# Long attention: scores taken 512 columns at a time, with the matmuls with V between a half's two score columns

## The edit

A unit now has 2 * NG * PIECES reductions, all of 512 columns; for the short sequence nothing changes in the counts. Each score matmul signals by itself and waits for the reduction of the same 512 columns of the half before. On TensorE the second 512 columns of a half's scores are issued behind the matmuls with V, and the first 512 ahead of them. VectorE's order of work across units is kept.

```diff
--- before.py
+++ after.py
@@ -1832,7 +1832,8 @@
     S = count * P
     W = min(S, 1024)
     NG = S // W
-    GP = 2 * NG + 2 * (NG - 1)
+    PIECES = W // 512
+    GP = 2 * NG * PIECES
     R = max(1, S // 1024)
     BR = count // R
     t0 = first * P
@@ -1871,11 +1872,8 @@
         def scores_of(g, m):
             return sc0[g % HD] if m == 0 else sc1[g % 2]
 
-        def pieces(k):
-            return [(k * W, W)] if k or NG == 1 else [(0, 512), (512, 512)]
-
         def reduced(g, k, piece, m):
-            return GP * g + (2 * piece if k == 0 else GP - 2) + m + 1
+            return GP * g + 2 * (PIECES * k + piece) + m + 1
 
         @block.sync
         def _(sp):
@@ -1890,7 +1888,7 @@
                 output.load(sp)
             for n in range(count):
                 if n + 2 < count:
-                    sp.wait_ge(s["sc_ready"], reduced(HD * n + HD - 1, NG - 1, 0, 1))
+                    sp.wait_ge(s["sc_ready"], reduced(HD * n + HD - 1, NG - 1, PIECES - 1, 1))
                     load_q(n + 2)
                 if following:
                     following.load(sp, n)
@@ -1932,7 +1930,7 @@
         @block.scalar
         def _(act):
             def exp(g, m):
-                act.wait_ge(s["red"], reduced(g, NG - 1, 0, m))
+                act.wait_ge(s["red"], reduced(g, NG - 1, PIECES - 1, m))
                 t = scores_of(g, m)
                 nc.scalar.activation(t[:, 0:S], t[:, 0:S], ACT.Exp, bias=nm[:, g % 2, m:m + 1], scale=-1.0,
                                      accum_out=rs[:, g % 2, m:m + 1]).then_inc(s["exp_done"], 1)
@@ -1988,18 +1986,16 @@
                         dve.wait_ge(s["wide1"], 8)
                     if g >= HD:
                         dve.wait_ge(s["tp_ready"], R * (g - HD + 1))
-                last = k == NG - 1
-                for i, (at, width) in enumerate(pieces(k)):
+                for i in range(PIECES):
+                    at, last = k * W + 512 * i, k == NG - 1 and i == PIECES - 1
                     for m in range(2):
                         dve.wait_ge(s["sc_ready"], reduced(g, k, i, m))
-                        if i:
-                            dve.wait_ge(s["red"], reduced(g, 0, i - 1, m))
-                        elif k:
-                            dve.wait_ge(s["red"], reduced(g, 0, 1, m))
-                        elif last and g >= 2:
+                        if k or i:
+                            dve.wait_ge(s["red"], reduced(g, k, i, m) - 2)
+                        elif g >= 2:
                             dve.wait_ge(s["exp_done"], 2 * (g - 2) + m + 1)
-                        nc.vector.tensor_tensor_reduce(out=scores_of(g, m)[:, at:at + width], in0=gb[m][:, at - k * W:at - k * W + width],
-                                                       in1=wide[:, away + at:away + at + width], scale=-SLOPES[h],
+                        nc.vector.tensor_tensor_reduce(out=scores_of(g, m)[:, at:at + 512], in0=gb[m][:, 512 * i:512 * i + 512],
+                                                       in1=wide[:, away + at:away + at + 512], scale=-SLOPES[h],
                                                        scalar=mx[:, g % 2, m:m + 1] if k or i else 3e38, op0=ALU.add, op1=ALU.min,
                                                        accum_out=(nm if last else mx)[:, g % 2, m:m + 1]).then_inc(s["red"], 1)
 
@@ -2054,23 +2050,21 @@
 
         @block.tensor
         def _(pe):
-            def scores(g, k):
+            def scores(g, k, first=0, past=PIECES):
                 n, h = g // HD, g % HD
-                if k == 0:
+                if k == 0 and first == 0:
                     if h == 0:
                         pe.wait_ge(s[f"q{n % 2}"], 16 * (n // 2) + 16)
                     if n == 0:
                         pe.wait_ge(s[f"k{h}"], 16)
-                for c in range(W // 512):
+                for c in range(first, past):
                     at = k * W + c * 512
                     for m, rows in enumerate((lower, upper)):
                         if k:
                             pe.wait_ge(s["red"], reduced(g, 0, c, m))
-                        elif c == 0 and g:
-                            pe.wait_ge(s["red"], reduced(g - 1, NG - 1, 0, m))
-                        last = nc.tensor.matmul(gb[m][:, c * 512:(c + 1) * 512], qz[n % 2][rows, h, :], kT[rows, h, at:at + 512], start=True, stop=True)
-                        if k == 0 or c == W // 512 - 1:
-                            last.then_inc(s["sc_ready"], 1)
+                        elif g:
+                            pe.wait_ge(s["red"], reduced(g - 1, NG - 1, c, m))
+                        nc.tensor.matmul(gb[m][:, c * 512:(c + 1) * 512], qz[n % 2][rows, h, :], kT[rows, h, at:at + 512], start=True, stop=True).then_inc(s["sc_ready"], 1)
 
             def turn(g, r):
                 if r == 0:
@@ -2109,15 +2103,21 @@
                 if output and n == count - 4 and h == 1:
                     pe.wait_ge(output.s["y_evac"], 2)
                 turn(g, 0)
+                if g + 2 < LAST and NG == 2:
+                    scores(g + 2, 1, 0, 1)
                 if g:
                     values(g - 1, 0)
                 if g + 2 < LAST and NG == 2:
-                    scores(g + 2, 1)
+                    scores(g + 2, 1, 1, 2)
                 if R == 2:
                     turn(g, 1)
+                    if g + 3 < LAST:
+                        scores(g + 3, 0, 0, 1)
                     if g:
                         values(g - 1, 1)
-                if g + 3 < LAST:
+                    if g + 3 < LAST:
+                        scores(g + 3, 0, 1, 2)
+                elif g + 3 < LAST:
                     scores(g + 3, 0)
                 if output and n == count - 4 and h == 0:
                     pe.wait_ge(s["tp_evac"], 2 * R * (g + 1))
```

## The computation

```python
def attend(args):                       # one block of 128 queries
    qb, q0 = args
    s = jnp.einsum('bqhmd,bkhmd->bhmqk', qb, k, preferred_element_type=f32)   # 4 heads, 2 maps m, d = 64
    dist = jnp.abs(qpos[:, None] - kpos[None, :]).astype(f32)
    s = s - slopes[None, :, None, None, None] * dist
    pr = jax.nn.softmax(s, axis=-1)
    att = pr[:, :, 0] - lam * pr[:, :, 1]
    return jnp.einsum('bhqk,bkhe->bqhe', att.astype(v.dtype), v)              # dv = 128
```

## Where the time went without the edit

| | |
|---|---|
| median of 3 runs | 3257.53 us |
| profiled execution, its own time | 3263.26 us |
| its span | 3261.5 us |
| PE busy | 3149.5 us (97%) |
| DVE busy | 2369.1 us (73%) |
| ACT busy | 1495.7 us (46%) |
| POOL busy | 802.0 us (25%) |
| mean granted clock of TensorE | 0.985 |
| L2071, score matmuls: busy | 322.5 us, x1088, 615 ns each |
| L2099, matmuls with V: busy | 298.9 us, x4352, 277 ns each |

### One profiled run, no edit

How to read it: one execution, slowest core, us unless ns; L and a number is a source line. 1 busy time by engine, 2 the same in 40 slices (tenths; PEclk the granted TensorE clock), 3 DMA queues, 4 the chain that set the end, 5 groups by cost and what they waited for, 6 DMA issues and landing times. The chain is left out here.

```text
span 3261.5 us, 62402 instructions
## 1 busy us (share of the span) xinstructions
PE 3149.5 (97%) x23985; PEld 2168.1 (66%) x23985; DVE 2369.1 (73%) x4110; ACT 1495.7 (46%) x3649; POOL 802.0 (25%) x987
## 2 busy tenths in 40 slices
PE   7999999999999999899999988899999989999998
PEld 6888787544444444799999977588888754444444
DVE  4676666599999995477777767788888978854444
ACT  4555555344444445244444433577777722212322
POOL 0333343300000000222222210344444432221221
PEclk9999999999999999899999998999999999999999
DMA  4444443822442332654444437300000065531121
GB/s 167 152 136 138 154 149 117 301 78 72 126 122 68 117 97 70 175 171 148 135 135 135 135 113 243 100 21 15 15 21 15 15 258 174 174 120 58 71 74 42
DMA packets 312278, 377.13 MB, mean 116 GB/s; under 512 B 121757, under 2 KB 233833, under 8 KB 309553
## 3 DMA queue, kind: packets, MB, share of 16 engines
q1 hardware_dynamic: 296832, 361.64, 34.4%
q10 hardware_dynamic: 15152, 11.50, 1.1%
HBM read 205.31 MB, written 167.77 MB: 114 GB/s over the span
## 5 line engine op out<-in xcount | busy, mean ns | idle before, releaser
L2071 PE MATMUL at_g<-at_kT,at_qz 64*128 64x512 f32 x1088 | 322.5, 615 | 15.2 <-PEq L44 8.1
L2099 PE MATMUL at_pb<-at_v,at_attT 64*128 64x128 f32 x4352 | 298.9, 277 | 3.4 <-ACT at_o L1953 1.9
L658 PE MATMUL cv_pj<-u_room,w 128*128 128x257 f32 x1248 | 280.1, 383 | 2.0 <-DVEq L491 1.1
L2099 PEld LDWEIGHTS at_pb<-at_v,at_attT 64*128 64x128 f32 x4352 | 279.0, 189 | 4.5 <-issue 4.2
L658 PEld LDWEIGHTS cv_pj<-u_room,w 128*128 128x128 f32 x1248 | 237.1, 191 | 46.6 <-issue 12.0
L1945 ACT COPY at_attT<-at_tb 128x512 f32<-128x512 f32 (+1 forms) x288 | 147.8, 568 | 149.4 <-PE at_tb L2085 149.3
L1080 PE MATMUL rs_tm<-w,rs_uT 128*128 128x512 f32 x480 | 207.7, 592 | 0.0
L2071 PEld LDWEIGHTS at_g<-at_kT,at_qz 64*128 64x128 f32 x1088 | 155.7, 191 | 67.9 <-issue 31.4
L1020 DVE TENSOR_TENSOR rs_tmp<-rs_tt,u_room 128x63 f32<-128x63 f32 (+20 forms) x189 | 169.7, 898 | 27.3 <-POOL rs_tt L907 21.6
L1080 PE MATMUL rs_tm<-w,x_pair 128*128 128x512 f32 x416 | 182.8, 599 | 6.7 <-PEq L44 6.7
L658 PE MATMUL cv_pj<-cv_uT,w 128*128 128x257 f32 x832 | 183.5, 379 | 0.0
(11 more groups left out here) (371 smaller groups left out, 7257.7 us busy)
## 6 DMA issues: line engine op xcount, KB each, us to landing
scratch_packs<-pack_room SPq DMA_DIRECT2D x19, 2048.0 KB, 6.7
pack_room<-scratch_packs SPq DMA_DIRECT2D x54, 640.0 KB, 4.1
un_pk<-scratch_packs SPq DMA_DIRECT2D x25, 640.0 KB, 4.1
w<-in_w_in_dram SPq DMA_DIRECT2D x6, 2048.0 KB, 14.4
scratch_gate<-rs_tok_out SPq DMA_DIRECT2D x40, 256.0 KB, 2.5
scratch_q_kT<-rs_qk_out SPq DMA_DIRECT2D x40, 256.0 KB, 4.7
scratch_local<-un_local_out SPq DMA_DIRECT2D x80, 128.0 KB, 1.9
at_v<-scratch_gate SPq DMA_DIRECT2D x20, 512.0 KB, 5.5
```

Of the source, the lines that this page charges most:

```text
L658: last = nc.tensor.matmul(pj[n % 3][0:r, 0:HALF], w[:, c, m * P:m * P + r], uT[b % 2][:, c, HALF * hf:HALF * hf + HALF], start=(c == 0), s ...
L2071: last = nc.tensor.matmul(gb[m][:, c * 512:(c + 1) * 512], qz[n % 2][rows, h, :], kT[rows, h, at:at + 512], start=True, stop=True)
L2099: last = nc.tensor.matmul(pb[i][:, 0:P], attT[g % 2][rows, c, :], v[rows, c, h * P:(h + 1) * P], start=(c == 0), stop=(c == count - 1))
```

## Timing with the edit

Change in run time: +1.1%.

The changed kernel takes 3293.67 us (median of 4 runs, 3290.98 to 3297.48) against 3257.28 us of the kernel before (median of 4 runs). The ratio is 1.0112, with a 95% interval from 1.0096 to 1.0127: slower by 36.4 us. The profiled execution took 3297.48 us, its span is 3295.7 us, and the mean granted clock is 0.986 (0.985 before), so the clock is not the cause.

The account below looks back on a forecast made before the run. The prediction took TensorE to set the pace before and a ring of 8.95 us per unit to bind after; 24 us over some 47 units plus 17 us in the last 16 gave 41 us, so 3298 us, between 3272 and 3318 us.

Parts of the forecast that it names:

- a ring of 8.95 us: Second attention phase, once per unit: evacuation, four reductions, combination, two reductions, second score matmul, values product; 8.95 us with handovers.
- VectorE idle ahead of the evacuation: Second attention phase: VectorE will idle ahead of its evacuation of the values product (L2021) and cannot use that time.
- VectorE's members: VectorE's steps in the ring: evacuation 0.35 us, four 512-column reductions 2.68, combination 1.75, two more reductions 1.4.
- the score matmul and the product with V: TensorE's steps in the ring: second score matmul, an estimated 0.5 us, and values product, 2.18 us.
- the 0.5 us that the forecast rests on: Second attention phase: the ring's 8.95 us is 0.5 us more per unit than the unit takes now.
- The last units: Last 16 units, with output-phase work on VectorE in the ring: 9.9 us against some 8.8 now, 17 us.
- The steady units ahead of these 16: Second attention phase: some 47 units pay 0.5 us each, 24 us.
- TensorE sets the pace of the kernel before: Second attention phase: TensorE sets the pace at 8.43 us per unit, while VectorE is busy 7.20 us per unit.
- the splitting only as a cost to VectorE: Two 1024-column reductions per unit become four of 512: at most 0.3 us more for VectorE.
- the short stall: Second attention phase: the change should remove the stall in which a half's first score matmul waits for VectorE.

## Review

### Why the prediction was right

**Main cause.** The change interleaves two kinds of matmuls on TensorE, in two places per unit: it issues a first column of scores ahead of matmuls with V. The second of these places puts the last matmuls with V of one unit behind a score matmul of another that waits for VectorE, while VectorE keeps its evacuation of that product ahead of the reductions which this score matmul waits for. This closes a ring through both engines once per unit of the long attention: evacuation 0.27 us, four reductions 2.56, combination 1.65, two reductions 1.42, score matmul and matmuls with V 3.00, together 8.90 us. The trace after has units 8.90 us apart, where they were 8.43 us before. With the score matmuls of this one place put back behind the matmuls with V, the splitting and the other interleave left in, the kernel took 3260.42 us against 3259.4 us of the kernel before measured beside it. With the other interleave put back and this one left in, it took 3296.68 us. With TensorE's order as changed and only VectorE's evacuation moved behind two reductions, it took 3268.91 us.

**Direction and mechanism: right.** I forecast a ring of 8.95 us through exactly these steps and VectorE idle ahead of the evacuation. The ring takes 8.90 us, and VectorE idles there 1.66 us per unit (56.4 us in 300 us, 34 times).

**That the ring's length came out so close is in part luck.** VectorE's members were taken too long: 6.18 us (0.35, 2.68, 1.75 and 1.4) against 5.90 measured, because the reductions and the combination were read from a unit of the kernel before and the evacuation was counted with its whole duration. TensorE's, the score matmul and the product with V, were taken too short: 0.5 and 2.18 us against 3.00 measured. The two errors of some 0.3 us cancel, and either of them alone is more than half of the 0.5 us that the forecast rests on.

**Size: 41 us forecast, 36.4 measured.** The last units, in which VectorE has output work too, were forecast at 17 us, as 16 units of 9.9 against 8.8 us. In the trace the last 16 intervals take on average 9.88 against 8.89 us, 15.9 us in all. That work is in 13 of them only; the other three are like the steady ones, 8.43 to 8.46 us before and 8.90 us after. The steady units ahead of these 16 were forecast at 24 us, 47 at 0.5 us, and took 21.8 us more, 45 at 0.48 us. The ring holds in the last units as well. Where VectorE multiplies by the norm's gain right behind the evacuation, the next reduction starts 1.14 us later, and the ring goes from 8.90 to the measured 10.03 us:

```profile
2609.88 0.35 DVE L2017 TENSOR_SCALAR at_o<-at_pb,at_ri 128x128 f32<-128x128 f32 x1 [1.66 <-PE at_pb L2093]
2610.14 1.21 DVE L1799 TENSOR_TENSOR at_kT<-at_kT,fn_ln_g 128x1024 f32<-128x1024 f32 x1
2611.28 0.68 DVE L1997 CUSTOM_DVE_ANT_0 pack_room<-at_g,at_wide 128x512 f32<-128x512 f32 x1
...
2619.91 0.35 DVE L2017 TENSOR_SCALAR at_o<-at_pb,at_ri 128x128 f32<-128x128 f32 x1 [1.66 <-PE at_pb L2093]
```

The third unit came 2.3 us earlier in the profiled run after than in the one before, for reasons outside these sums. So the last units of the two traces lie 35.4 us apart.

**What the prediction had wrong beside it.** It said that TensorE sets the pace of the kernel before, and it counted the splitting only as a cost to VectorE. With the same work for TensorE in the same order, the splitting alone makes the kernel 10.6 us faster, 3248.82 us, and a unit 8.18 us. The pace of the kernel before was a ring through both engines too:

```profile
2302.68 0.29 PEld L2071 LDWEIGHTS at_g<-at_kT,at_qz 64*128 64x128 f32 x3 [0.22 <-DVE at_nm L2001]
...
2308.57 1.28 DVE L2001 CUSTOM_DVE_ANT_0 pack_room<-at_g,at_wide,at_mx 128x1024 f32<-128x1024 f32 x1 [0.68 <-PE at_g L2071]
...
2311.12 0.29 PEld L2071 LDWEIGHTS at_g<-at_kT,at_qz 64*128 64x128 f32 x3 [0.22 <-DVE at_nm L2001]
```

TensorE needs 5.89 us from the score matmul that waited to the scores that VectorE waits for, with no wait for another engine in between. VectorE's two reductions of 1024 columns and the start of the next score matmul, which waits for the second of them, take 2.55 us: 8.44 us. In 300 us VectorE waited there and at a unit's first reduction for 40.4 us; with all reductions at 512 columns 2.2 us are left. So the change holds a gain of 10.6 us, the splitting, and a loss of some 47.9 us (3296.68 less 3248.82) through one interleave. The other interleave, alone with the splitting, gains nothing either: it costs 11.6 us (3260.42 less 3248.82). The forecast did not need to see the gain, because it compared the ring with the period of the kernel before, and the gain lies within that difference.

It also said that the change should remove the short stall in which a half's first score matmul waits for VectorE. It did not: in 300 us weight loads of score matmuls waited for VectorE for 8.0 us before (36 times) and for 16.9 us after (69 times).

**A full TensorE was no bound.** PE was busy 100.00 of 100 us (2250 to 2350 us) at 8.43 us per unit and still at 8.90 us. The Trainium skill, "Perfetto Trace Analysis", section "Identifying the Most-Contended Engine", says that the matmul busy share is not a good measure of how close TensorE is to its peak; this trace agrees, with 1329 and 1268 records in such 100 us. The page recommends two others in its place: the matmul work done per time (MFU), which counting records gives here up to a factor, and the summed time of the weight loads as a share of the window. Both can be compared here, if the sum is not taken for the busy time of PEld, in which loads that overlap count once. In 300 us of the long attention (2150 to 2450 us), the kernel after and the one with the splitting alone have the following rows. Their columns are the stretch, its length, and the busy us (and records) of PE, PEld, DVE, ACT and POOL, then PEclk, the DMA share and GB/s. The kernel after:

```profile
2150.00:2450.00 300.00, 299.96 (x3767) 247.06 (x3767) 241.02 (x674) 213.62 (x306) 133.37 (x101) 1.00 0.05 17
```

The one with the splitting alone:

```profile
2150.00:2450.00 300.00, 299.86 (x4113) 237.50 (x4111) 263.66 (x736) 232.91 (x330) 143.72 (x111) 1.00 0.06 18
```

The second does 9% more matmuls, with 9.56 us less weight load busy, so the busy time of PEld orders the two the wrong way round. The sum over the weight loads does not: from their counts and mean times (3767 and 4111 loads, of about 0.187 us for scores and V and 0.138 us for transposes) it is some 652 us after and 714 us with the splitting alone, also 9% more. Here both of the page's measures agree with the period of a unit.

**What stays open.** With the change in place and only VectorE's evacuation moved, the kernel still takes 20.1 us more than with the splitting alone (3268.91 against 3248.82), and a unit 8.46 us and not 8.18. A ring through GpSimd, in which the evacuation then stands, accounts for it (8.47 us), but the chain through the exponentials had only 0.03 us to spare, and nothing here separates them.

### What to carry to other kernels

Before an instruction is moved on one engine, follow the ring that it closes: from it through every wait, on all engines, back to the same instruction one iteration later, with the durations from start to start. If the sum exceeds the present period the move costs the difference in every iteration: here 0.47 us per unit, with VectorE idle for 1.66 us of it. Work placed between two members of the ring adds its own time, as VectorE's multiplication by the norm's gain did, with 1.14 us. Look also for the instruction on the other engine that has to move with it, and try the parts of such a change apart: here the splitting was worth 10.6 us, and one of the two interleaves lost more than four times as much.

### What the runs showed of the hardware

Splitting a reduction cost little. A 1024-column one takes 1.28 us and the next starts 1.20 us after it (from 2593.22 to 2594.42 us in the trace before), two of 512 columns start 0.67 us apart, so a pair takes 1.34 us, 0.14 us more. By the same starts the second 512 columns of a long reduction take 0.53 us (1.20 less 0.67), so 0.14 us is an estimate of what a reduction costs whatever its width. The durations (0.74 against 1.28 us) would have given 0.20 us. VectorE's 0.35 us evacuation delays the next start by only 0.27 us. And TensorE's records show matmuls of two kinds at once: in the changed kernel 28 matmuls with V ran from 2302.24 us on, while a score matmul of 0.59 us had begun at 2302.17 us, all of them on 64 rows. The profile models the ends of matmuls, so how long the two overlap is not measured.
